# Gates with stacked weight halves, retention one strip earlier, and a residual scaled while it is turned

## The chip, the cores and the metric

The kernel runs on one core of one Trainium2 chip. The metric is the device time of one launch in microseconds (us); lower is better. A comparison of this kernel can tell about 0.2% (3.3 us) from no change.

## What is computed

One sequence of 512 tokens, 1024 features, passes two blocks, all in float32. The first block (convolution, sliding-window attention, memory attention, two feed-forward layers) is not touched by the change. The second block is one layer of this form:

```python
h = rms_norm(x, norm_pre)
proj = h @ w_in                       # 7320 columns, 24 of them are g_n
q_n, k_c, v_c, k_s, v_s, k_w, v_w, g_n, z_n, q_r, k_r, v_r, z_r, m_a, m_b = split(proj)
gate_n = (g_n + b_nsa_gate)           # sigmoid inside; three gates for each of 8 heads
o_a = nsa(q_n, k_c, v_c, k_s, v_s, k_w, v_w, gate_n)   # compressed + selected + window
y_a = (o_a * silu(z_n)) @ w_nsa_o
o_b = retention(q_r, k_r, v_r)        # 4 heads, decay mask, normalised by head
y_b = (o_b * silu(z_r)) @ w_ret_o
merged = sigmoid(m_a) * y_a + sigmoid(m_b) * y_b
x = x + rms_norm(merged @ w_out, norm_post)
```

The input `x` of this block is itself the first block's output after a final norm: the last residual times a gain per feature and a factor per token.

## The kernel before

Features lie on the partitions, the 512 tokens on the free axis. The work is a numbered series of *strips*, 0 to 262: strip n multiplies the activations by one slice of a weight matrix, 128 output features wide (24 for the gates), into one bank of PSUM. To keep float32 accuracy with the fast matmul format, every operand is split in a high and a low part, and a strip adds three products for each of its 8 slices of the inner dimension: high by high (L1767), low activation by high weight (L1768), high activation by low weight (L1769). A full strip is 24 matmuls of 512 columns; the strips of `w_nsa_o` (odd n from 216 to 230) have 4 slices and are 12.

For each strip, SyncE's queue loads the weights in `raw` (4 slots), ScalarE copies the high part to `w_hi` (L695), VectorE subtracts for the low part `w_lo` (L1072), two slots each, TensorE multiplies, and VectorE empties the bank (the "epilogue"). The semaphores `w_lo_ready`, `blk_done` and `lin_read` count these steps. Nothing is scheduled automatically: each engine runs its own `for n in range(N_SECOND, N_END)` and what it does at step n is written out by hand, so an engine's order is the order of the lines in that loop.

Beside the strips of the second block (184 on) lies the rest:

- Step 193: `spread(V_PRE)` (L1786) sends a factor per token across the partitions by a matmul, and ScalarE copies it to `acc2`. Strips 219 to 226 use it to scale `x` (L1682); from strip 231 on `x1_turn` (L2197) turns `x` so that tokens lie on the partitions, and VectorE copies it back (L1673).
- Strip 194 gives the 24 gate rows. ScalarE applies the sigmoid, TensorE turns it with four transposes at step 196 (L2269), VectorE copies `gate_n`. Then come the scores of the attention's second unit, `ns_scores_of(1)` (L2114), which also need `kw`, rotated by VectorE (L1434) and summed by GpSimd (L659). Step 195 begins with `ns_scores_of(0)`, which needs `ks`, made the same way, and goes on with `cmp_scores` (L2102).
- Retention, four heads h. `ret_scores(h)` (L2164), VectorE's `ret_mask(h)`, `ret_values(h)` (L2174), VectorE's `ret_statistics(h)`, GpSimd's power, VectorE's `ret_norm(h)` (L1561), `ret_turn(h)` (L2186), and the copies `ret_evac(h)`. A head takes one strip step for each of scores, values and turn, starting at `RT_FIRST` = 213. So the turn of head 2 stands at step 217 and that of head 3 at step 218, and what lies between the values of head 2 and its turn is the scores of head 3 and strip 216, which is one of the short ones.
- The decay table of the mask is loaded on ScalarE's queue at step `RT_FIRST - 1`, behind ScalarE's work of that step (L1055).
- Banks: `bank_of` puts strips 194 to 218 in bank 0, and from 219 on alternates 0 and 1, since banks 1 to 7 are used by attention and retention. A strip in the same bank as the one before waits for that one's epilogue.

Of the kernel before, what the change touches and what calls it, by code (L numbers as in the profile page):

```python
# [47 lines left out]
NREL = 383  # L48
COPIES = 16
# [53 lines left out]
def build(nc, a, out):  # L103
# [50 lines left out]
    gate_b = sb(rest, "gate_b", [24, 1])  # L154
# [67 lines left out]
    oa = at("oa", [P, GH, S], F32, g0 + 40 * K1)  # L222
    hidT = at("hidT", [2 * NCMP, 2, 256], F32, g0 + 16 * K1)
# [130 lines left out]
    gate_sig = sem("gate_sig")  # L354
# [58 lines left out]
    NS_FIRST, RT_FIRST = N_RET, N_ZN + 2  # L413
# [10 lines left out]
    def width(n):  # L424
        return 24 * KT if n == N_GATE else GH * P if N_MA <= n < N_ZR and (n - N_MA) % 2 else KT * P
# [71 lines left out]
    with nc.Block() as block:  # L497
# [3 lines left out]
        def _(sp):  # L501
# [19 lines left out]
            for dst, src in ((w2, "cmp_w2"), (masks, "masks"), (gate_b, "gate_b")):  # L521
                sp.dma_start(dst[:], a[src]).then_inc(small2_in, 16)
# [35 lines left out]
            load(N_GATE, N_GATE % RAW, a["w_gates"], 24 * KT)  # L558
# [123 lines left out]
        def _(act):  # L682
# [27 lines left out]
            def spread(v, dst, cols=S, bank=stat_bank):  # L710
                act.wait_ge(norm_spread, v + 1)
                act.activation(dst, ps[:, bank, 0:cols], ACT.Copy).then_inc(rstd_ready, 1)
# [263 lines left out]

            def gate_strip(n, func):
# [30 lines left out]
            for n in range(N_SECOND, N_END):  # L1008
# [6 lines left out]
                if n > N_SECOND:  # L1015
                    if not short(n):
                        epilogue(n - 1)
                    if n + 1 < N_END:
# [9 lines left out]
                if n == N_SECOND + 9:  # L1028
                    spread(V_PRE, acc2[:], bank=5)
# [11 lines left out]
                if n == N_RET:  # L1041
                    act.wait_ge(small2_in, 16 * 4)
                    act.wait_ge(lin_read, out_index(N_GATE) + 1)
                    act.activation(tmp[0:24, 2, :], tmp[0:24, 2, :], ACT.Sigmoid, bias=gate_b[:])\
                        .then_inc(gate_sig, 1)
# [10 lines left out]
                if RT_FIRST + 2 <= n < RT_FIRST + 2 + RH:  # L1056
                    ret_evac(n - RT_FIRST - 2)
# [8 lines left out]
        def _(dve):  # L1066
# [368 lines left out]

            def turn(n):
# [4 lines left out]
            def windows_of(i, g, odd):  # L1441
# [6 lines left out]
                dve.wait_ge(small2_in, 16 * 4)  # L1448
# [124 lines left out]
            def epilogue(n):  # L1573
# [5 lines left out]
                elif n == N_GATE:  # L1579
                    dve.wait_ge(blk_done, n + 1)  # L1580
                    dve.tensor_tensor(tmp[0:24, 2, :], ps[0:24, bank, :], rstd[0:24, :], ALU.mult)\
# [44 lines left out]
            for n in range(N_SECOND, N_END):  # L1626
# [4 lines left out]
                if n == N_RET + 1:  # L1631
                    dve.wait_ge(gate_mm, 1)
                    dve.tensor_copy(gate_n[:], ps[:, 6, 0:24 * TB].rearrange("p (b c) -> p b c", b=TB))\
                        .then_inc(gate_ready, 1)
# [44 lines left out]
                if N_MA + 4 <= n < N_MA + 4 + KT:  # L1679
                    k = n - N_MA - 4  # L1680
                    dve.wait_ge(rstd_ready, V_PRE + 1)
                    dve.scalar_tensor_tensor(x[:, k, :], x[:, k, :], gains[:, G_FINAL, k:k + 1], acc2[:],  # L1682
                                             ALU.mult, ALU.mult).then_inc(x1_ready, 1)
# [23 lines left out]
                if RT_FIRST + 2 <= n < RT_FIRST + 2 + RH:  # L1707
                    ret_evac(n - RT_FIRST - 2)
# [30 lines left out]
        def _(pe):  # L1739
# [43 lines left out]
            def spread(v, tiles=TB, bank=stat_bank):  # L1783
# [693 lines left out]
```

## Time and profile before

| | us |
|---|---|
| median of 3 runs | 1658.15 (1657.92 to 1658.49) |
| the profiled execution, its own time | 1657.95 |
| span of its trace | 1656.0 |
| TensorE busy in it | 1621.1 |
| VectorE, ScalarE, GpSimd busy | 872.4, 572.6, 139.4 |
| mean granted TensorE clock | 0.997 |

The profiled execution lies within 0.2 us of the median. Its time is 1.95 us longer than the span, and what a change takes from the span it takes from the time. "Busy" counts each matmul to the end of its pipeline, and neighbours overlap: a 512-column matmul is listed with about 0.39 us, but the next one starts 0.23 us later. So costs on TensorE are read from start to start.

### The profile page before, as it was taken

Reading aid. Unit: us, or ns where it says so; the run is one execution under the profiler, and the core shown is the slowest. Engines: PE = TensorE matmul, PEld = TensorE weight load, DVE = VectorE, ACT = ScalarE, POOL = GpSimd, SP = SyncE. Lnnn points to the kernel's source line nnn. Section 1 sums busy time; section 2 is a strip of 40 time slices with the busy share of each in tenths; the row PEclk is TensorE's granted clock in tenths of the full one; section 3 lists DMA queues with packets and bytes.
Section 4 is the critical chain, followed back from the end, with each engine's and each line's share of the span. In section 5 each row is a group of like instructions: output and inputs, shape, how many; then the busy total and the mean of one; then the engine's idle time right before and its main releaser. Section 6 shows DMA issues by size and latency. Waiting matters only on the chain.

```text
span 1656.0 us, 20546 instructions
## 1 busy us (share of the span) xinstructions
PE 1621.1 (98%) x7706; PEld 1299.1 (78%) x7706; DVE 872.4 (53%) x1174; ACT 572.6 (35%) x965; POOL 139.4 (8%) x123
## 2 busy tenths in 40 slices
PE   7999999999999999999999999999999999999997
PEld 6877888888888876678888888887677677888885
DVE  5566654444523466764444443337666655555443
ACT  5333432232222345543323323322355541233222
POOL 3100200000000000030000001113211101000001
PEclk9999999999999999999999999999999999999999
DMA  5322323222333331132322332252111111233231
GB/s 213 128 76 89 97 90 101 99 91 101 113 105 99 69 111 33 38 110 89 101 100 90 101 123 95 88 203 66 64 54 50 51 64 32 83 103 100 90 102 77
DMA packets 43246, 152.70 MB, mean 92 GB/s; under 512 B 5325, under 2 KB 8622, under 8 KB 42670
## 3 DMA queue, kind: packets, MB, share of 16 engines
q1 hardware_dynamic: 42114, 148.36, 27.1%
q10 hardware_dynamic: 1068, 3.47, 0.7%
q8 instruction: 42, 0.69, 0.2%
q14 instruction: 22, 0.18, 0.0%
HBM read 149.42 MB, written 2.39 MB: 92 GB/s over the span
## 4 chain that ended last, share of the span: by engine, by line
PE 58%; DVE 3%; issue 1%; ACT 0%; POOL 0%; DVEq 0%; ACTq 0%; POOLq 0%
PE ps L1767 16%; PE ps L1769 15%; PE ps L1768 15%; PE ps L2114 1%; PE ps L2128 1%; PE ps L2150 1%; PE ps L2174 1%; PE ps L2214 1%; PE ps L2213 1%; PE ps L2215 1%; PE ps L1942 1%; PE ps L2062 0%; PE ps L1974 0%; PE ps L2164 0%; PE ps L1959 0%
## 5 line engine op out<-in xcount | busy, mean ns | idle before, releaser
L1767 PE MATMUL ps<-a_hi,w_hi 128*128 128x512 f32 (+1 forms) x1368 | 544.7, 398 | 10.9 <-DVE a_lo L1077 8.6
L1769 PE MATMUL ps<-a_hi,w_lo 128*128 128x512 f32 (+1 forms) x1368 | 534.6, 391 | 0.0
L1768 PE MATMUL ps<-a_lo,w_hi 128*128 128x512 f32 (+1 forms) x1368 | 534.5, 391 | 0.0
L1072 DVE TENSOR_TENSOR w_lo<-raw,w_hi 128x1024 fp32r<-128x1024 f32 (+4 forms) x262 | 334.6, 1277 | 257.7 <-ACT w_hi L695 252.2
L695 ACT ACTIVATE w_hi<-raw 128x1024 fp32r<-128x1024 f32 (+4 forms) x262 | 274.7, 1048 | 313.7 <-PE ps L1769 289.0
L1767 PEld LDWEIGHTS ps<-a_hi,w_hi 128*128 128x128 f32 (+1 forms) x1368 | 257.0, 188 | 73.3 <-issue 17.0
L1769 PEld LDWEIGHTS ps<-a_hi,w_lo 128*128 128x128 f32 (+1 forms) x1368 | 256.9, 188 | 55.3
L1768 PEld LDWEIGHTS ps<-a_lo,w_hi 128*128 128x128 f32 (+1 forms) x1368 | 257.2, 188 | 52.4 <-issue 1.0
L1098 DVE TENSOR_TENSOR tmp<-ps,rstd 128x512 f32<-128x512 f32 x121 | 83.4, 691 | 182.6 <-PE ps L1769 172.4
L1767 PE MATMUL ps<-g_hi,w_hi 128*128 128x512 f32 x352 | 137.0, 389 | 0.0
L1768 PE MATMUL ps<-g_lo,w_hi 128*128 128x512 f32 x352 | 137.0, 389 | 0.0
L1769 PE MATMUL ps<-g_hi,w_lo 128*128 128x512 f32 x352 | 137.0, 389 | 0.0
L602 POOL TENSOR_TENSOR acc<-acc,sq 128x512 f32<-128x512 f32 (+1 forms) x40 | 52.2, 1306 | 537.8 <-ACT sq L704 535.9
L845 ACT ACTIVATE g_hi<-tmp 128x512 f32 (+1 forms) x44 | 27.8, 632 | 198.6 <-DVE tmp L1272 198.6
L1767 PEld LDWEIGHTS ps<-g_hi,w_hi 128*128 128x128 f32 x352 | 66.1, 188 | 13.8
L1769 PEld LDWEIGHTS ps<-g_hi,w_lo 128*128 128x128 f32 x352 | 66.1, 188 | 13.8
L1768 PEld LDWEIGHTS ps<-g_lo,w_hi 128*128 128x128 f32 x352 | 66.1, 188 | 13.6
L1111 DVE TENSOR_TENSOR x<-x,ps 128x512 f32<-128x512 f32 (+1 forms) x40 | 27.4, 686 | 87.8 <-PE ps L1769 87.8
L841 ACT ACTIVATE tmp<-tmp 128x512 f32<-128x512 f32 x44 | 27.8, 632 | 122.8 <-DVE tmp L1098 122.8
L1077 DVE SCALAR_TENSOR_TENSOR a_lo<-x,gains,a_hi 128x512 fp32r<-128x512 f32 (+1 forms) x40 | 38.5, 973 | 33.8 <-ACT a_hi L707 33.8
L1276 DVE TENSOR_TENSOR g_lo<-tmp,g_hi 128x512 f32 (+1 forms) x44 | 30.5, 692 | 38.8 <-ACT g_hi L845 38.8
L707 ACT ACTIVATE a_hi<-x,gains 128x512 fp32r<-128x512 f32 (+1 forms) x40 | 28.1, 714 | 59.0 <-DVE x L1111 55.6
(271 smaller groups left out, 1739.8 us busy)
## 6 DMA issues: line engine op xcount, KB each, us to landing
raw<-w SPq DMA_DIRECT2D x135, 512.0 KB, 3.4
raw<-w8b SPq DMA_DIRECT2D x70, 512.0 KB, 3.4
raw<-w_down SPq DMA_DIRECT2D x32, 704.0 KB, 4.0
w<-cmp_w SPq DMA_DIRECT2D x2, 2048.0 KB, 10.9
raw<-w_out_first SPq DMA_DIRECT2D x8, 320.0 KB, 2.9
raw<-w_nsa_o SPq DMA_DIRECT2D x8, 256.0 KB, 2.6
out<-o_t SPq DMA_DIRECT2D x4, 512.0 KB, 3.2
bias<-rel_scratch SPq DMA_DIRECT2D x8, 192.0 KB, 7.1
```

What stands on the lines that cost most here:

```text
L602: pool.tensor_tensor(acc[:, 0:cols], acc[:, 0:cols], sq[:, k % 2, 0:cols], ALU.add).then_inc(acc_ready, 1)
L695: act.activation(w_hi[:, slot, 0:w], raw[:, raw_slot, 0:w], ACT.Copy)\
L707: act.activation(a_hi[:, k, :], x[:, k, :], ACT.Copy, scale=gains[:, g, bass.ds(k, 1)])\
L841: act.activation(tmp[:, 2 * j, :], tmp[:, 2 * j, :], ACT.Silu).then_inc(silu_ready, 1)
L845: act.activation(g_hi[:, m, :], tmp[:, 2 * j + 1, :], ACT.Copy).then_inc(g_hi_ready, 1)
L1072: dve.tensor_tensor(w_lo[:, slot, 0:w], raw[:, raw_slot, 0:w], w_hi[:, slot, 0:w].bitcast(F32), ALU.subtract).then_inc(w_lo_ready, 1)
L1077: dve.scalar_tensor_tensor(a_lo[:, k, :], x[:, k, :], gains[:, g, bass.ds(k, 1)], a_hi[:, k, :].bitcast(F32), ALU.mult, ALU.subtract)\
L1098: ins = dve.tensor_tensor(dst, ps[:, bank, :], rstd[:], ALU.mult)
L1276: dve.tensor_tensor(g_lo[:, m, :], tmp[:, 2 * j + 1, :], g_hi[:, m, :].bitcast(F32), ALU.subtract)\
L1767: pe.matmul(o, wh, a_h, start=start and at == 0, stop=False)
L1768: pe.matmul(o, wh, a_l, start=False, stop=False)
L1769: ins = pe.matmul(o, wl, a_h, start=False, stop=stop and at == kt - 1)
```

## The change

Three things are changed, and what they need around them.

**Gates.** The gate weights are padded from 24 to 32 columns. High and low halves lie side by side for each slice (`w_hi` holds both, 64 columns), so strip 194 has two matmuls for each slice, `both` by `a_hi` and `both` by `a_lo`, with 64 output rows: 32 of the high weight and 32 of the low. A matmul with a stacked unit matrix (`gate_rows`, 64 by 24) turns the tile and adds the two halves, after one with a row of ones has put the bias in the bank. These matmuls stand at step 195, between the first attention scores and `cmp_scores`, and ScalarE's sigmoid reads the result out of PSUM at once.

**Retention.** `RT_FIRST` is 212, so each of the first three heads is one step earlier. `RET_TURNS` puts the turn of head 3 at step 218, where it was. Strip 217 goes to bank 2, so strips 216 and 217 run one behind the other, and VectorE makes the low weights of strip 217 ahead of head 3's statistics. The decay table is issued one step earlier.

**Residual.** The spread of `V_PRE`, its diagonal and its copy are gone. `x` is scaled by the gain alone, and the factor per token is multiplied in when `x` is read back turned.

```diff
-    NS_FIRST, RT_FIRST = N_RET, N_ZN + 2
+    NS_FIRST, RT_FIRST = N_RET, N_ZN + 1
+    RET_TURNS = {**{RT_FIRST + 2 + h: h for h in range(RH - 1)}, RT_FIRST + 6: RH - 1}
...
-            return 0 if n < RT_FIRST + 6 else n % 2
+            return 2 if n == N_MA + 2 else 0 if n < N_MA + 4 else n % 2
...
+                    sp.dma_start(gate_rows[:], a["gate_rows"]).then_inc(gate_in, 16)
+                    sp.dma_start(gate_b[:], a["gate_b"]).then_inc(gate_in, 16)
...
-                if n == N_SECOND + 9:
-                    spread(V_PRE, acc2[:], bank=5)
...
-                    act.activation(tmp[0:24, 2, :], tmp[0:24, 2, :], ACT.Sigmoid, bias=gate_b[:])\
-                        .then_inc(gate_sig, 1)
+                    act.wait_ge(gate_mm, 1)
+                    act.activation(gate_n[:], ps[:, 6, 0:24 * TB].rearrange("p (b c) -> p b c", b=TB), ACT.Sigmoid)\
+                        .then_inc(gate_ready, 1)
...
-                if RT_FIRST + 2 <= n < RT_FIRST + 2 + RH:
-                    ret_evac(n - RT_FIRST - 2)
+                if n in RET_TURNS:
+                    ret_evac(RET_TURNS[n])
...
+                if n == N_MA + 1:
+                    split(n + 1, width(n + 1))
                 if RT_FIRST + 1 <= n < RT_FIRST + 1 + RH:
                     ret_statistics(n - RT_FIRST - 1)
-                if N_SECOND < n < N_END - 1:
+                if n + 1 == N_GATE:
+                    gate_split()
+                elif N_SECOND < n < N_END - 1 and n != N_MA + 1:
                     split(n + 1, width(n + 1))
...
-                if n == N_SECOND + 8:
-                    dve.wait_ge(norm_spread, V_LAST + 1)
-                    diagonal(V_PRE)
...
-                    dve.tensor_copy(x[:, k, :], ps[:, 2 + k % 2, :]).then_inc(x1_turned, 1)
+                    dve.tensor_tensor(x[:, k, :].rearrange("p (b f) -> p b f", b=TB),
+                                      ps[:, 2 + k % 2, :].rearrange("p (b f) -> p b f", b=TB),
+                                      rs[:].unsqueeze(2).to_broadcast([P, TB, P]), ALU.mult).then_inc(x1_turned, 1)
...
-                    dve.scalar_tensor_tensor(x[:, k, :], x[:, k, :], gains[:, G_FINAL, k:k + 1], acc2[:],
-                                             ALU.mult, ALU.mult).then_inc(x1_ready, 1)
+                    dve.tensor_scalar(x[:, k, :], x[:, k, :], gains[:, G_FINAL, k:k + 1], None, ALU.mult)\
+                        .then_inc(x1_ready, 1)
...
+            def gates_of(n):
+
+                slot, bank = n % 2, bank_of(n)
+                pe.wait_ge(w_lo_ready, n + 1)
+                for k in range(KT):
+                    both = w_hi[:, slot, 2 * GW * k:2 * GW * (k + 1)]
+                    pe.matmul(ps[0:2 * GW, bank, :], both, a_hi[:, k, :], start=k == 0, stop=False)
+                    ins = pe.matmul(ps[0:2 * GW, bank, :], both, a_lo[:, k, :], start=False, stop=k == KT - 1)
+                ins.then_inc(blk_done, 1)
+
+            def gate_rows_of():
+
+                pe.wait_ge(lin_read, out_index(N_GATE) + 1)
+                pe.wait_ge(gate_in, 16 * 2)
+                bank_read(N_SECOND + 3)
+                pe.matmul(ps[:, 6, 0:24 * TB], ones[0:1, :], gate_b[:], start=True, stop=False)
+                for b in range(TB):
+                    ins = pe.matmul(ps[:, 6, 24 * b:24 * b + 24], tmp[0:2 * GW, 2, b * P:(b + 1) * P],
+                                    gate_rows[:], start=False, stop=b == TB - 1)
+                ins.then_inc(gate_mm, 1)
...
                     u = n - 1 - NS_FIRST
                     if u == 0:
                         pe.wait_ge(gate_ready, 1)
+                        bank_read(N_SECOND + 9)
                         ns_scores_of(1)
...
-                    pe.wait_ge(lin_read, out_index(N_GATE) + 1)
+                    pe.wait_ge(lin_read, out_index(N_GATE))
...
                     ns_scores_of(0)
+                    gate_rows_of()
                     cmp_scores()
...
                 if n == RT_FIRST:
                     pe.wait_ge(ns_exp, GH * NS)
+                if n == RT_FIRST + 1:
                     pe.wait_ge(oa_ready, TB)
+                if n == RT_FIRST + 2:
                     bank_read(N_ZN - 1)
...
+                if n == N_MA + 2:
+                    pe.wait_ge(rt_att, TB * RH)
```

Two places show how the order moves. The line numbers of the changed kernel are those of its own file, some 20 higher.

VectorE around strips 216 and 217, before: `BN_STATS` is head 2's statistics, the third row the low weights of strip 217, `att` the mask of head 3, `on` the norm of head 2, `ob` its copy after the turn of head 1, `merged` the epilogue of strip 216.

```order
L1547 BN_STATS bn_81<-ps 128x6 x4
L1550 BN_AGGR bn_82<-bn_81 128x2 x4
L1552 TENSOR_SCALAR bn_82<-bn_82 128x4
L1072 TENSOR_TENSOR w_lo<-raw,w_hi 128x1024
L1537 TENSOR_TENSOR att<-ps,decay 128x512
...
L1561 TENSOR_SCALAR on<-ps,bn_82 128x256 x4
L1566 COPY ob_152<-ps 128x512
L1613 TENSOR_TENSOR merged<-tmp,ps 128x512
L1547 BN_STATS bn_81<-ps 128x6 x4
```

The same place in the changed kernel; here `BN_STATS` is head 3's statistics.

```order
L1111 TENSOR_TENSOR tmp<-ps,rstd 128x512
L1085 TENSOR_TENSOR w_lo<-raw,w_hi 128x1024
L1568 BN_STATS bn_80<-ps 128x6 x4
L1571 BN_AGGR bn_81<-bn_80 128x2 x4
L1573 TENSOR_SCALAR bn_81<-bn_81 128x4
L1582 TENSOR_SCALAR on<-ps,bn_81 128x256 x4
L1587 COPY ob_154<-ps 128x512
L1634 TENSOR_TENSOR merged<-tmp,ps 128x512
L1085 TENSOR_TENSOR w_lo<-raw,w_hi 128x512
```

Low weights of strip 217 now stand ahead of the statistics, no mask lies between statistics and norm, and the epilogue of strip 216 has moved behind the last norm.

TensorE in steps 195 and 196 of the changed kernel, from the masks that end `ns_scores_of(0)` to the second scores:

```order
L2137 MATMUL ps<-masks 128x128 x4
L2235 MATMUL ps<-gate_b,ones 128x96
L2237 MATMUL ps<-gate_rows,tmp 128x24 x4
L2117 MATMUL ps<-masks 128x496
L2122 MATMUL ps<-kc,qn 128x62 x8
...
L1789 MATMUL ps<-a_hi,w_lo 128x512
L2134 MATMUL ps<-kw,qn 128x128 x4
```

Before, the two gate rows were not there, and the four transposes L2269 stood between strip 195 and the second scores.

## Rows read from the trace of the kernel before

**Rows 1.** Page, part 1: engine, busy us (share of span), instructions.

```profile
PE 1621.1 (98%) x7706; PEld 1299.1 (78%) x7706; DVE 872.4 (53%) x1174; ACT 572.6 (35%) x965; POOL 139.4 (8%) x123
```

**Rows 2.** Stages: start:end, length, busy by engine, granted clock, DMA share, GB/s.

```profile
1354.00:1397.00 43.00, 43.00 (x196) 34.69 (x195) 27.07 (x66) 10.14 (x14) 5.21 (x3) 1.00 0.14 46
1401.00:1406.60 5.60, 5.60 (x23) 4.73 (x21) 0.00 (x0) 0.60 (x1) 0.00 (x0) 0.74 0.00 0
```

**Rows 3.** TensorE's timeline, strips 211 to 218: start, us, instruction, [idle, releaser].

```profile
1348.41 0.60 PE L2043 MATMUL ps<-ident,t 128*128 128x128 f32 x4
1349.35 0.50 PE L1767 MATMUL ps<-a_hi,w_hi 128*128 128x512 f32 x1 [0.35 <-DVE tmp L1098]
...
1374.51 1.03 PE L2186 MATMUL ps<-ident,on 128*128 128x128 f32 x8
1375.38 0.81 PE L2174 MATMUL ps<-vr,att 128*128 128x256 f32 x3
...
1379.70 2.32 PE L2164 MATMUL ps<-qr,kr 128*128 128x512 f32 x8
1381.78 0.48 PE L1767 MATMUL ps<-a_hi,w_hi 128*128 128x512 f32 x1
...
1387.34 0.92 PE L2186 MATMUL ps<-ident,on 128*128 128x128 f32 x7
...
1399.87 1.37 PE L2186 MATMUL ps<-ident,on 128*128 128x128 f32 x8 [2.27 <-DVE on L1561]
...
1406.58 0.58 PE L1767 MATMUL ps<-a_hi,w_hi 128*128 128x512 f32 x1
...
1413.79 0.47 PE L1767 MATMUL ps<-ya_hi,w_hi 128*128 128x512 f32 x1
```

**Rows 4.** VectorE's timeline in retention: heads 1 (copy of head 0) and 2.

```profile
1385.72 0.68 DVE L1566 COPY ob<-ps 128x512 f32<-128x512 f32 x1
...
1392.73 1.42 DVE L1547 BATCH_NORM_STATS2 bn<-ps 128x6 f32<-128x256 f32 x4 [4.50 <-PE ps L2174]
...
1394.55 1.22 DVE L1072 TENSOR_TENSOR w_lo<-raw,w_hi 128x1024 fp32r<-128x1024 f32 x1
...
1397.28 1.89 DVE L1561 TENSOR_SCALAR on<-ps,bn 128x256 f32<-128x256 f32 x4
```

**Rows 5.** ScalarE's timeline, last attention copy; then a DMA issue: KB, us to landing.

```profile
1344.58 0.60 ACT L969 ACTIVATE oa<-ps 128x512 f32<-128x512 f32 x1 [4.07 <-PE ps L2156]
...
decay<-decay ACTq DMA_DIRECT2D x1, 1024.0 KB, 4.8
```

**Rows 6.** TensorE's timeline, spread and strip 193, strip 194, steps 195 and 196.

```profile
1157.41 1.02 PE L1786 MATMUL ps<-diag,ones 128*128 128x512 f32 x2
1158.36 0.46 PE L2072 MATMUL ps<-ident,hidT 62*128 62x62 f32 x4
...
1165.40 0.42 PE L1767 MATMUL ps<-a_hi,w_hi 128*24 128x512 f32 x1
...
1170.74 0.39 PE L1769 MATMUL ps<-a_hi,w_lo 128*24 128x512 f32 x1
1171.90 0.72 PE L2114 MATMUL ps<-ks,qn 64*128 64x128 f32 x8 [0.77 <-DVE tmp L1581]
...
1173.00 1.89 PE L2102 MATMUL ps<-kc,qn 128*128 128x62 f32 x16
...
1182.00 0.39 PE L1769 MATMUL ps<-a_hi,w_lo 128*128 128x512 f32 x1
1182.54 0.39 PE L2269 MATMUL ps<-ident,tmp 24*128 24x24 f32 x4
1183.28 0.71 PE L2114 MATMUL ps<-kw,qn 64*128 64x128 f32 x8 [0.35 <-DVE gate_n L1633]
```

**Rows 7.** GpSimd's timeline: the sums that end `ks` and `kw`.

```profile
1168.41 1.30 POOL L659 TENSOR_TENSOR ks<-ks,t 128x512 f32<-128x512 f32 x1 [5.78 <-DVE t L1434]
...
1181.11 1.28 POOL L659 TENSOR_TENSOR kw<-kw,t 128x512 f32<-128x512 f32 x1 [10.15 <-DVE t L1434]
```

More of the change, by code:

```diff
@@ L424, in width @@
     def width(n):
-        return 24 * KT if n == N_GATE else GH * P if N_MA <= n < N_ZR and (n - N_MA) % 2 else KT * P
+        return GW * KT if n == N_GATE else GH * P if N_MA <= n < N_ZR and (n - N_MA) % 2 else KT * P
     ROPE = {N_SECOND: (0, kcr[:]), **{N_SECOND + 4 + t: (0, qn[:, t, :]) for t in range(GH)},
@@ L520, in _ @@
             sp.dma_start(sinks[:], a["sinks"].partition_broadcast(P)).then_inc(small_in, 16)
-            for dst, src in ((w2, "cmp_w2"), (masks, "masks"), (gate_b, "gate_b")):
+            for dst, src in ((w2, "cmp_w2"), (masks, "masks")):
                 sp.dma_start(dst[:], a[src]).then_inc(small2_in, 16)
@@ L708, in operand, with spread @@
                     .then_inc(a_hi_ready, 1)
-            def spread(v, dst, cols=S, bank=stat_bank):
+            def spread(v, dst, cols=S):
                 act.wait_ge(norm_spread, v + 1)
-                act.activation(dst, ps[:, bank, 0:cols], ACT.Copy).then_inc(rstd_ready, 1)
+                act.activation(dst, ps[:, stat_bank, 0:cols], ACT.Copy).then_inc(rstd_ready, 1)
             def residual(k, q, v, g, slot, first=False):
@@ L1580, in epilogue @@
                     dve.wait_ge(blk_done, n + 1)
-                    dve.tensor_tensor(tmp[0:24, 2, :], ps[0:24, bank, :], rstd[0:24, :], ALU.mult)\
+                    dve.tensor_tensor(tmp[0:2 * GW, 2, :], ps[0:2 * GW, bank, :], rstd[0:2 * GW, :], ALU.mult)\
                         .then_inc(lin_read, 1)
@@ L1781, in sums, with spread @@
                 ins.then_inc(norm_sum, 1)
-            def spread(v, tiles=TB, bank=stat_bank):
+            def spread(v, tiles=TB):
                 pe.wait_ge(norm_diag, v + 1)
-                pe.matmul(ps[:, bank, 0:tiles * P], ones[:],
+                pe.matmul(ps[:, stat_bank, 0:tiles * P], ones[:],
                           diag[:, 0:tiles, :].rearrange("p b t -> p (b t)"),
@@ L2261, in _ @@
                 if n == N_SECOND + 4:
-                    pe.wait_ge(small2_in, 16 * 4)
+                    pe.wait_ge(small2_in, 16 * 3)
                 if NS_FIRST + 2 <= n <= NS_FIRST + NS:
                     ns_values(n - 2 - NS_FIRST)
-                if n == N_RET + 1:
-                    pe.wait_ge(gate_sig, 1)
-                    bank_read(N_SECOND + 9)
-                    for b in range(TB):
-                        ins = pe.transpose(ps[:, 6, 24 * b:24 * b + 24], tmp[0:24, 2, b * P:(b + 1) * P],
-                                           ident[0:24, 0:24])
-                    ins.then_inc(gate_mm, 1)
                 if NS_FIRST < n <= NS_FIRST + NS:
@@ L2300, in _ @@
                 if n == N_SECOND + 9:
-                    bank_read(N_SECOND + 2)
-                    spread(V_PRE, bank=5)
                     hidden_turn()
@@ L2328, in _ @@
                     strip(n, a_hi, a_lo, bank_of(n), ready=(a_lo_ready, 4 * KT) if n == N_SECOND else None,
-                          rows=24 if n == N_GATE else P,
                           aside=(lambda k, n=n: beside_ns(n, k)) if NS_FIRST < n <= NS_FIRST + NS else None)
@@ L2438 @@
                                strips(z_r), mb_ret, w["w_out_2"].reshape(KT, P, D)]),
-        "w_gates": g_n.reshape(KT, P, 24).transpose(1, 0, 2).reshape(P, KT * 24),
+        "w_gates": np.pad(g_n.reshape(KT, P, 24), ((0, 0), (0, 0), (0, GW - 24))).transpose(1, 0, 2)
+                     .reshape(P, KT * GW),
+        "gate_rows": np.concatenate([np.eye(GW, 24, dtype=np.float32)] * 2),
         "w_nsa_o": strips(w["w_nsa_o_2"][pairs_n]),
```

47 lines of the change are left out of this document (30 added, 17 removed).

## The prediction

> **What bounds the kernel now.** The engine shares come first: TensorE is busy for 1621.1 of 1656.0 us, VectorE for 53% of the span [rows 1]. So almost nothing is gained by making another engine shorter; time can come from TensorE alone, as matmuls that go or as waits that go. The list of TensorE's waits in the second block is short, and its timeline shows where they are. I read that timeline from start to start of neighbouring groups, since the listed durations overlap.
>
> In retention, [rows 3] give the clean price of each piece: eight turn transposes 1374.51 to 1375.38, 0.87 us; the values of a head 1375.38 to 1379.70, 4.32; the scores 1379.70 to 1381.78, 2.08; a full strip 1381.78 to 1387.34, 5.56, and so 2.78 for a short one. Up to 1387.34 no step of the heads is late. Then the turn of head 2 comes at 1399.87 after a wait of 2.27 us for VectorE's norm, and even the matmuls behind it are slow: from 1399.87 to 1406.58 a turn and the values take 6.71 us instead of 0.87 + 4.32 = 5.19. The granted clock explains it: it is 1.00 over the 43 us before and 0.74 from 1401.0 to 1406.6 [rows 2], a mean of the levels 2.4 and 1.2 GHz, right after the 2.27 us in which TensorE stood. The wait costs its length and 1.5 us behind it.
>
> The page "TensorE: Matmul & The Clock Gate" of the Trainium skill says (HAM oscillation — how this bites in real kernels) that an idle TensorE falls back to half its clock; the trace agrees, 0.74 after the wait against 1.00 ahead of it.
>
> In front of the attention, the chain that makes `ks` and `kw` (VectorE's rotation, then GpSimd's sum) ends near the moment when TensorE wants it [rows 6, 7]; here a gain on TensorE can turn into a wait for GpSimd, so it must be counted step by step.
>
> **Retention: what moves.** From the turn of head 1 at 1387.34 to strip 218 at 1413.79 lie 26.45 us [rows 3]. The work in it is turn, values, scores, short strip, turn, values, full strip, turn: 0.87 + 4.32 + 2.08 + 2.78 + 0.87 + 4.32 + 5.56 + 0.87 = 21.67. So 4.78 us are lost, waits and slow clock together. In the changed order the same pieces stand, but after the values of head 2 come scores 3 and a full strip (2.08 + 5.56 = 7.64), and after the values of head 3 a short strip and then a full one with no wait between (2.78 + 5.56 = 8.34). Does VectorE make it?
>
> - Head 2: in [rows 4] its statistics start at 1392.73 and its norm ends at 1397.28 + 1.89 = 1399.17, 6.4 us later, and the start is some 0.2 behind the values; 6.7 in all against 7.64. It even has half a strip's low weights less to make there (1.22 for a full strip).
> - Head 1: its turn needs the copy of head 0, which ends at 1385.72 + 0.68 = 1386.40, 0.94 ahead of the turn at 1387.34. The low weights made in that step were those of short strip 216; in the new order they are those of strip 215, a full one, and half of 1.22 is 0.5 to 0.6 more. Margin 0.4. This is the tightest place.
> - Head 3: neither low weights nor mask lie between statistics and norm, 1397.28 - 1394.55 = 2.7 less: 4.0. GpSimd's power, until now hidden beside them, may give back as much as that again; I bound it at 5.8. Against 8.34 there is room.
> - Strip 218, in bank 0 behind 216, needs copy, epilogue and low weights behind that norm: each about the 0.68 of a 512-column copy [rows 4], so 5.8 + 2.0 = 7.8 at most, against 8.34 + 0.87 = 9.21. Strip 217 in bank 2 needs nobody's epilogue, and its low weights are made ahead of the statistics; were they behind, TensorE would wait for them, since a short strip leaves 2.78.
> - The decay table: issued now behind ScalarE's last attention copy, 1344.58 + 0.60, and landing 4.8 us later [rows 5], at 1350. The values of head 0 come when turn (0.4), scores and strip 212 are through, 1348.41 + 0.4 + 2.08 + 5.56 = 1356.4, and the masks ahead of them take 2.7 - 1.2 = 1.5, so the table is wanted by 1354.9. Hidden, with near 5 us to spare.
>
> So all of the 4.78 should go. At strip 212 a little more: the turn's four transposes and a wait for strip 211's epilogue take 1349.35 - 1348.41 = 0.94, 0.35 of it listed as wait [rows 3]; now the scores of head 0 stand in that gap. I take 0.4. Retention: 5.2 us. With no wait left, the clock has no reason to fall.
>
> **Gates and spread.** From [rows 6]:
>
> - The spread goes: 1158.36 - 1157.41 = 0.95. Its diagonal on VectorE and its copy on ScalarE were beside strips and cost nothing.
> - Strip 194: 24 matmuls, 23 intervals from 1165.40 to 1170.74, 0.232 each. A matmul's pace hangs on its 512 columns: 24 output rows already cost as much as 128, so 64 will. Eight fewer: 1.86.
> - The wait before `ns_scores_of(0)`: TensorE was free at 1170.97 and began at 1171.90, 0.93, for the epilogue of strip 194. It no longer waits for that, but for `ks`: the sum ends at 1168.41 + 1.30 = 1169.71 [rows 7], and moves ahead only by the spread's 0.95, to 1168.76. TensorE comes at 1170.97 - 0.95 - 1.86 = 1168.16. A wait of 0.7 with the signal's delay. Gain 0.2: a part of what strip 194 gives is kept only because the old wait was as long.
> - Added: the bias and four gate matmuls. They are float32 and take two passes each, ten in all. The nearest row with 128 weight columns and few moving ones is `kc` by `qn`: 16 passes in 1.89 us, 0.16 of it the tail that overlaps (0.39 listed against 0.23 from start to start), so 1.73, 0.108 each. 10 x 0.108 = 1.08. The bound below: the four 24-row transposes of L2269 take 0.39 with the tail of the last, some 0.08 each, so 0.8. I take 1.08, since it is the same kind of pass. They need strip 194's epilogue, which lies beside `ns_scores_of(0)` (1.1 us, 1171.90 to 1173.00, with the first mask matmul).
> - The old transposes go: from 1182.00 + 0.23 to 1183.28 lay 1.05 us of wait, transposes, wait. What is late next is `kw`: its sum ends at 1181.11 + 1.28 = 1182.39 [rows 7], 0.16 behind the end of strip 195, and its chain hangs on `cmp_scores` as strip 195 does, so both move together. With the signal 0.26. Gain 0.79.
>
> Sum: 0.95 + 1.86 + 0.2 - 1.08 + 0.79 = 2.7 us.
>
> The same page of the Trainium skill (Step-by-step: what each phase is for) has it that loading weights takes time by the number of columns, whatever the rows. By that rule the 64-row gate loads cost like the 128-row loads of `kc` by `qn`, and the time is the one forecast; by the 24-row transposes it would be 0.3 lower.
>
> **Edits at nothing.** Scaling `x` and reading it back turned are done beside strips of 5.6 us on an engine that is half idle [rows 1]; a copy of that size out of PSUM takes 0.68 [rows 4], and were the multiplication double that, each of the eight would still lie beside its own strip. Two small loads more on SyncE's queue stand 60 us ahead of their use. ScalarE's sigmoid on 96 columns comes out of PSUM while `cmp_scores` run; ScalarE changes its function table there as before.
>
> **Sum.** The profiled execution: 1657.95 - 5.2 - 2.7 = 1650.05. It stood 0.2 below the median of the runs, so against the median 1658.15 the forecast is 1650.2 (1650.25 rounded down): 0.5% faster. What no other place gives back is told by [rows 1]: TensorE is the bound throughout, the loads and low weights run ahead.
>
> **The rivals.**
>
> - *Retention is late elsewhere.* The margin of 0.4 at head 1's turn is gone, or ScalarE and GpSimd add to the norms, and one or two turns wait 0.5 to 1 us, perhaps with a piece of slow clock. For it: margins of 0.4 and 0.9 are read from one execution. Against: such waits would be short, and the 0.35 at strip 212 did not lower the clock of the 43 us behind it [rows 2, 3]. Time 1651 to 1652.7. 12%.
> - *The reorder gains nothing:* the wait of 2.27 us only moves, from the turn of head 2 to that of head 3 or to strip 218, and takes the clock down there too. VectorE would have to need 11 us from statistics to the epilogue of strip 216, where the rows give at most 7.8. Time 1658.15 - 2.7 - 0.4 = 1655.0, which is within 0.2%. 4%.
> - *Slower:* the decay table. If it lands not 4.8 us after its issue but much later, VectorE's first mask waits, TensorE's `ret_values(0)` behind it, and the clock falls (1.5 us). The table is wanted by 1354.9; the time passes the old one by 0.2% when waits and clock cost 7.9 + 3.3 = 11.2 us, so when the wait is 9.7 us and it lands at about 1364.6, 19 us after issue, four times what it took. At a wait of 10.3 the time is 1650.2 + 10.3 + 1.5 = 1662. 1%; and 1% for some other wait of that size.
> - *The gates cost less than counted:* the ten passes at 0.08 and `ks` ready as TensorE comes, since VectorE is rid of the diagonal. Time 1649.2. Within the likeliest case's range.
>
> **How the numbers follow.** The forecast, 1649.0 to 1651, has 82%; late elsewhere 12%; nothing from the reorder 4%; slower 2%. The range reaches from 1649.0 (cheap gate passes, the `ks` wait of 0.7 gone) to 1652.6 (a late turn or two) and leaves out some 10 to 15%. A comparison of this kernel can tell about 0.2%, 3.3 us, so faster means below 1654.8: 93%; within: 5%; slower: 2%.
>
> **What would show it.** Right: the turns of heads 2 and 3 with no listed wait and a granted clock of 1.00 from strip 212 to 219; strip 218 about 60 us behind the turn that opens step 212, where it was 65.4; strip 194 in 3.7 us; ten passes in about 1.1 us at step 195; `ns_scores_of(0)` waiting some 0.7 for GpSimd's `ks`, `ns_scores_of(1)` some 0.3 for `kw`. Wrong: a wait above 1 us at any turn, at strip 218 or at `ret_values(0)`, a clock below 1.00 in retention, or gate passes that take 2 us. The forecast fails most easily if VectorE's chain after head 0 is longer than the rows say, since three heads then follow one another at that spacing.

## The result

The changed kernel took 1654.06 us in the median of 15 runs (1649.57 to 1656.87), beside 1658.02 for the kernel before in as many runs on the same chip (1656.46 to 1659.39). The ratio is 0.9968 with a 95% interval of 0.9960 to 0.9977. So it is faster, by 0.3% where 0.5% was forecast, and 1654.06 lies outside the range of 1649.0 to 1652.6.

The runs tell more than their median. They are not spread round one value: four took 1649.6 to 1649.7, three 1651.2 to 1651.4, five 1654.1 to 1655.0, three 1655.6 to 1656.9. The profiled execution is one of the third group, 1654.30 us with a span of 1652.5. The kernel before isn't one value either: over all runs on record here it took 1656.1 to 1660.2. The forecast of 1650.2 lies near the fastest group, and what follows is the search for what the others lose.

**Retention in the profile after.** TensorE's timeline from the last strip ahead of retention to strip 218; lines stand 20 further down than before, so L2206 is the turn. These rows answer to [rows 3].

```profile
1350.98 0.60 PE L2063 MATMUL ps<-ident,t 128*128 128x128 f32 x4
...
1370.98 1.03 PE L2206 MATMUL ps<-ident,on 128*128 128x128 f32 x8
...
1383.81 1.03 PE L2206 MATMUL ps<-ident,on 128*128 128x128 f32 x8
...
1396.63 1.04 PE L2206 MATMUL ps<-ident,on 128*128 128x128 f32 x8
...
1410.02 1.03 PE L2206 MATMUL ps<-ident,on 128*128 128x128 f32 x8
1410.81 0.48 PE L1787 MATMUL ps<-ya_hi,w_hi 128*128 128x512 f32 x1
```

No row carries a wait in brackets, nor does any row left out between them. The table of windows has a granted clock of 1.00 over all of it (the columns are the stretch, its length, then the busy time of TensorE, its weight loads, VectorE, ScalarE and GpSimd, the clock, the DMA share and GB/s):

```profile
1348.00:1411.00 63.00, 63.00 (x295) 51.67 (x294) 40.19 (x94) 15.23 (x21) 6.22 (x4) 1.00 0.17 54
```

From the turn that opens step 212 to strip 218 it was 1413.79 - 1348.41 = 65.38 us; now it is 1410.81 - 1350.98 = 59.83. That is 5.55 gained, where 5.2 was forecast.

**The front in the profile after.** The same timeline from the passes of the compressed keys to strip 196. L2226 and L2227 are the stacked gate matmuls, L2134 the scores of a unit, L2235 and L2237 the bias and the gate rows, L2122 the compressed scores, L1787 a strip. These rows answer to [rows 6].

```profile
1163.61 0.43 PE L2104 MATMUL ps<-hid,w 128*64 128x31 f32 x8
...
1164.53 0.45 PE L2226 MATMUL ps<-a_hi,w_hi 128*64 128x512 f32 x1
...
1168.03 0.40 PE L2227 MATMUL ps<-a_lo,w_hi 128*64 128x512 f32 x1
1169.09 0.72 PE L2134 MATMUL ps<-ks,qn 64*128 64x128 f32 x8 [0.66 <-POOL ks L664]
...
1170.07 0.46 PE L2235 MATMUL ps<-gate_b,ones 1*128 1x96 f32 x2
1170.46 1.07 PE L2237 MATMUL ps<-gate_rows,tmp 64*128 64x24 f32 x8
1171.46 0.39 PE L2117 MATMUL ps<-masks 128*128 128x496 bf16 x1
1171.68 3.42 PE L2122 MATMUL ps<-kc,qn 128*128 128x62 f32 x16
1174.89 0.62 PE L2117 MATMUL ps<-masks 128*128 128x496 bf16 x1
1175.31 3.51 PE L2122 MATMUL ps<-kc,qn 128*128 128x62 f32 x16
1178.58 0.77 PE L1787 MATMUL ps<-a_hi,w_hi 128*128 128x512 f32 x1
...
1185.85 0.72 PE L2134 MATMUL ps<-kw,qn 64*128 64x128 f32 x8
```

Down to 1171.46 it goes nearly as forecast: strip 194 takes 15 intervals in 3.50 us, 0.233 each, and the wait for `ks` is 0.66. Then the same sixteen passes (a *pass* is one trip of moving columns through TensorE; a float32 matmul of few columns is listed as two) that took 1.89 in [rows 6] take 3.42 and 3.51, with no wait beside them. The windows of the same trace say why:

```profile
1164.40:1168.30 3.90, 3.90 (x20) 2.11 (x17) 3.21 (x8) 0.43 (x1) 0.75 (x1) 1.00 0.24 67
1169.10:1171.00 1.90, 1.90 (x19) 1.58 (x19) 1.43 (x2) 1.77 (x2) 0.96 (x1) 1.00 0.06 19
1171.00:1174.00 3.00, 3.00 (x18) 2.94 (x18) 0.75 (x2) 2.41 (x7) 0.00 (x0) 0.63 0.52 168
1174.00:1178.50 4.50, 4.50 (x23) 4.42 (x22) 0.00 (x0) 0.63 (x4) 0.00 (x0) 0.50 0.01 5
1178.50:1182.00 3.50, 3.50 (x10) 2.82 (x10) 3.07 (x7) 0.34 (x1) 0.00 (x0) 0.50 0.00 0
1182.00:1185.50 3.50, 3.50 (x16) 2.86 (x16) 2.77 (x5) 1.39 (x3) 1.29 (x1) 1.00 0.00 0
```

The granted clock drops from 1.00 to 0.50, from 2.4 to 1.2 GHz, and stays there until 1182. TensorE is listed as busy for every microsecond of it. What it did before the drop is a wait of 0.66 and then *thin* passes (24 to 128 moving columns behind each load of 128 weight columns) and one mask pass of 496; among the thin ones are the ten that the change adds. The strips on either side are *dense*: matmuls of 512 columns, one behind the other.

One length serves to compare kernels from here on, the **front**: from the first pass of the compressed keys (`hid,w`) to the first scores on `kw`. In this profile it is 1185.85 - 1163.61 = 22.24. Before it was 1183.28 - 1164.47 = 18.81, by [rows 6] and this row of TensorE's timeline before:

```profile
1164.47 0.43 PE L2084 MATMUL ps<-hid,w 128*64 128x31 f32 x8
```

### The profile page after: what moved, and what is told of

The parts are those of the page before. It is cut to its first block, busy times and chain, and to the rows that moved or that the text cites. A ratio compares the mean times of both kernels' runs of the same rounds, so it can differ in the third digit from the quotient of the medians.

```text
span 1652.5 us, 20534 instructions
## 1 busy us (share of the span) xinstructions
PE 1621.4 (98%) x7702; PEld 1300.6 (79%) x7702; DVE 870.9 (53%) x1172; ACT 571.3 (35%) x964; POOL 138.9 (8%) x123
## 4 chain that ended last, share of the span: by engine, by line
PE 56%; issue 2%; DVE 2%; POOL 1%; ACT 0%; DVEq 0%; POOLq 0%; ACTq 0%
PE ps L1787 15%; PE ps L1789 15%; PE ps L1788 15%; PE ps L2134 1%; PE ps L2148 1%; PE ps L2170 1%; PE ps L2194 1%; PE ps L2255 1%; PE ps L2254 1%; PE ps L2256 1%; PE ps L2184 1%; PE ps L1962 1%; PE ps L1994 0%; POOL qn L659 0%; POOL qn L664 0%
## 5 line engine op out<-in xcount | busy, mean ns | idle before, releaser
L1787 PE MATMUL ps<-a_hi,w_hi 128*128 128x512 f32 x1360 | 541.5, 398 | 11.3 <-DVE a_lo L1090 8.6
L1789 PE MATMUL ps<-a_hi,w_lo 128*128 128x512 f32 x1360 | 531.0, 390 | 0.0
L1788 PE MATMUL ps<-a_lo,w_hi 128*128 128x512 f32 x1360 | 530.8, 390 | 0.0
L1787 PEld LDWEIGHTS ps<-a_hi,w_hi 128*128 128x128 f32 x1360 | 256.1, 188 | 73.9 <-issue 16.6
L1789 PEld LDWEIGHTS ps<-a_hi,w_lo 128*128 128x128 f32 x1360 | 256.0, 188 | 54.6
L1788 PEld LDWEIGHTS ps<-a_lo,w_hi 128*128 128x128 f32 x1360 | 256.4, 189 | 51.4 <-issue 1.0
L1787 PE MATMUL ps<-g_hi,w_hi 128*128 128x512 f32 x352 | 136.9, 389 | 0.0
L1787 PEld LDWEIGHTS ps<-g_hi,w_hi 128*128 128x128 f32 x352 | 66.1, 188 | 13.7
```

The costliest lines, as they stand in the source:

```text
L1787: pe.matmul(o, wh, a_h, start=start and at == 0, stop=False)
L1788: pe.matmul(o, wh, a_l, start=False, stop=False)
L1789: ins = pe.matmul(o, wl, a_h, start=False, stop=stop and at == kt - 1)
```

## The experiments

Theory A: the ten added passes lengthen the row of thin passes between strips 194 and 195, and in many executions, not in all, the clock falls in it. Rivals: B, the front without the spread does this by itself; C, the shorter strip 194 has its part; D, the loss is in retention; E, the gate passes are a bad kind by themselves. Each kernel was timed in at least five runs beside the kernel before, whose median lay between 1658.0 and 1658.4. Five runs are few where a kernel has several times: 9 of the 20 runs of the changed kernel lose nothing in the front, so five such runs in a row would come by luck alone in some 2% of cases (0.45 to the fifth power). One such kernel is a hint; below there are four without such a loss: without the gate rows, with them inside strip 195, with eight redundant matmuls, and the last one.

**The changed kernel again**, unaltered.

> The changed kernel once more, unaltered, to see whether its time is one number or several. Theory A (the thin passes ahead of strip 195, which the ten gate passes lengthen, let the clock fall to 1.2 GHz in some executions and not in others): times between 1649.6 and 1656.9 again, in steps rather than round one value; and where the profile has the mask and key passes of the compressed scores at 1.00, its time is near 1650, where it has them at 0.50, near 1654. Rival D (what is missing was lost in the retention): the compressed scores read alike in this profile and in the first, and the retention differs.

1653.96 (1649.79, 1651.80, 1653.96, 1654.19, 1654.36). Its profile is of 1654.19 us and again has the slow passes, with a front of 1185.76 - 1163.56 = 22.20; the clock drops a little later:

```profile
1171.00:1174.00 3.00, 3.00 (x21) 2.94 (x21) 0.69 (x2) 2.46 (x7) 0.00 (x0) 0.73 0.54 162
1174.00:1178.50 4.50, 4.50 (x21) 4.36 (x21) 0.26 (x1) 0.58 (x4) 0.00 (x0) 0.50 0.02 8
```

Of the 20 runs of this kernel 11 took 1653.9 or more. No profile was taken of one of the others.

**Retention alone**, on the kernel before. These are the first lines of the edit; the order of the work and the waits of the retention part follow, as in the full change:

```diff
-    NS_FIRST, RT_FIRST = N_RET, N_ZN + 2
+    NS_FIRST, RT_FIRST = N_RET, N_ZN + 1
+    RET_TURNS = {**{RT_FIRST + 2 + h: h for h in range(RH - 1)}, RT_FIRST + 6: RH - 1}
...
-            return 0 if n < RT_FIRST + 6 else n % 2
+            return 2 if n == N_MA + 2 else 0 if n < N_MA + 4 else n % 2
...
```

> The kernel before with the retention's part of the change alone (first retention strip 212, bank 2 for strip 217, the last turn one strip later, the split of strip 217 ahead). Theory A: the retention part is whole, 1658.0 - 5.2 = 1652.8, with runs as close together as those of the kernel before (within 1.5), and the compressed scores at clock 1.00. Rival D (the spread or the missing 3.9 comes from the retention): above 1654, or a spread of 5 or more.

1652.67 (1652.00 to 1653.81), 5.4 under the kernel before, with a front of 18.81 as before. This row of its timeline opens strip 218:

```profile
1407.94 0.47 PE L1770 MATMUL ps<-ya_hi,w_hi 128*128 128x512 f32 x1
```

It stands 59.85 us behind the turn at 1348.09, in the changed kernel 59.83. The runs spread over 1.8, a little more than the 1.5 expected, and all lie below 1654. D falls: what is missing isn't lost in retention. The gain of 5.4 is one of medians; between the fastest runs (1652.0 and 1656.1) it is 4.1. No execution of the kernel before near 1656.1 was profiled. The mean granted clock of those executions is 0.998, where the others have 0.995 to 0.997, so they may be executions without the slow clock behind the turn of head 2; that isn't shown.

**Gates alone**, the same edit undone in the changed kernel.

> The changed kernel with the retention's part undone: gates with stacked weight, and no norm spread in strip 193. Theory A: 2.7 less than before where the clock holds (1655.3), some 5 more than that where it falls (1660), so a median between 1657 and 1660 and a spread of 4 or more. Rival D: 1655.3 and close together.

1658.59 (1655.19 to 1660.88, 12 runs), ratio 1.0001 (0.9992 to 1.0010): this half of the change gives nothing in the median. Its fastest run is 2.9 under the median of the kernel before, near the forecast gain of 2.7, but only 0.9 under that kernel's fastest run. Its profile, of 1658.25 us, has a front of 20.62 and the drop:

```profile
1171.00:1174.00 3.00, 3.00 (x24) 2.94 (x24) 0.79 (x2) 2.36 (x7) 0.00 (x0) 0.83 0.53 164
1174.00:1178.50 4.50, 4.50 (x20) 4.30 (x19) 0.65 (x2) 0.68 (x4) 0.00 (x0) 0.50 0.02 7
```

**Without the gate rows.** Only the bias reaches the sigmoid, so this kernel leaves the gates' own values out of its output:

```diff
-                for b in range(TB):
-                    ins = pe.matmul(ps[:, 6, 24 * b:24 * b + 24], tmp[0:2 * GW, 2, b * P:(b + 1) * P],
-                                    gate_rows[:], start=False, stop=b == TB - 1)
...
```

> The changed kernel without the four matmuls that sum the high and low half of the gates and turn them; the bias alone goes to the sigmoid, so the gates' values are left out of the output. Theory A: the thin stretch is 1.0 shorter and the clock holds in most executions: 1648.5 to 1649.5, close together, the compressed scores in 3.9. Rival B (any order of the work ahead of strip 195 without the spread has this fall; the gate passes have no part in it): still several values up to 1656, and 0.50 in the compressed scores.

1650.39 (1648.71 to 1650.51). Eight passes less in one place, 1.0 us of work by their row, and the median falls by 3.7. The passes of the compressed scores are back at their old price:

```profile
1172.40 1.89 PE L2122 MATMUL ps<-kc,qn 128*128 128x62 f32 x16
```

Strip 194 is as short here and the spread as absent, so B falls: the two are not enough by themselves. Whether the missing spread has a part beside the gate passes was not tried; no kernel put it back. The median lies 0.9 over the expectation; the row on the clock at 30 us, under *what else the runs showed*, accounts for it.

**The gate passes inside strip 195**, the same instructions behind the compressed scores and the strip's first three matmuls:

```diff
                     ns_scores_of(0)
-                    gate_rows_of()
                     cmp_scores()
...
-                          aside=(lambda k, n=n: beside_ns(n, k)) if NS_FIRST < n <= NS_FIRST + NS else None)
+                          aside=(lambda k, n=n: beside_ns(n, k)) if NS_FIRST < n <= NS_FIRST + NS
+                          else (lambda k: gate_rows_of() if k == 0 else None) if n == NS_FIRST else None)
```

> The changed kernel with the ten gate passes moved by one strip slice: behind the first three of the 24 matmuls of strip 195 instead of ahead of the compressed scores. Same instructions, same count. Theory A (the passes lengthen the stretch of thin work, and it is that stretch that lets the clock fall): the compressed scores at clock 1.00 in 3.9, and 1649.6 to 1651.4 in nearly all runs. Rival B (the short strip 194 alone, or the missing spread, sets it off): still 1654 or more in half the runs. Rival E (these passes are a bad kind by themselves, wherever they stand): the clock falls behind them, within strip 195.

1651.08 (1649.48 to 1651.34), a front of 1182.71 - 1165.23 = 17.48, and nothing lost in it:

```profile
1165.23 0.43 PE L2104 MATMUL ps<-hid,w 128*64 128x31 f32 x8
...
1171.81 1.89 PE L2122 MATMUL ps<-kc,qn 128*128 128x62 f32 x16
1173.53 0.39 PE L2117 MATMUL ps<-masks 128*128 128x496 bf16 x1
1173.76 1.89 PE L2122 MATMUL ps<-kc,qn 128*128 128x62 f32 x16
1176.34 0.46 PE L2235 MATMUL ps<-gate_b,ones 1*128 1x96 f32 x2
1176.72 1.07 PE L2237 MATMUL ps<-gate_rows,tmp 64*128 64x24 f32 x8
...
1182.71 0.71 PE L2134 MATMUL ps<-kw,qn 64*128 64x128 f32 x8
```

The clock is 1.00 in all windows from 1164 to 1185. With the same passes at another place the median is 3 us lower, so E falls. 17.48 is the *clean* front of these instructions, with the clock at 1.00, in this order; 22.24 - 17.48 = 4.8 is then about what the slow clock took in the first profile. (Two estimates for the order of the changed kernel agree: 17.57, further below, gives 4.7, and its spans are 1652.5 in the profiled run and 1647.8 in the fastest, also 4.7 apart.)

**The gate passes last**, behind the compressed scores and directly ahead of strip 195.

> The changed kernel with the ten gate passes behind the 34 passes of the compressed scores instead of ahead of them, directly before strip 195: the stretch of thin work is as long, and its order another. Theory A (its length counts): several values again, 1649.6 to 1657. Rival E (passes with 24 moving columns right after the wait for the rotation start it): the clock holds, 1649.6 to 1651.4.

1652.48 (1651.31 to 1653.51), a front of 18.95. The row of thin passes is as long as in the changed kernel, and the clock still falls, but late in it, so that mostly strip 195 pays:

```profile
1175.00:1177.00 2.00, 2.00 (x17) 1.79 (x15) 1.35 (x3) 0.00 (x0) 0.00 (x0) 0.93 0.25 100
1177.00:1179.00 2.00, 2.00 (x6) 1.61 (x6) 1.97 (x5) 1.88 (x4) 0.00 (x0) 0.50 0.00 0
```

The loss in the front is 18.95 - 17.48 = 1.5 instead of 4.8. The clock does not hold, as E had it. A expected several values up to 1657, and this missed too: the runs are closer together, and none is of the fastest group. So the order has a part, in how much is lost. The profiled run lost another 1.6 near its start, at 30 us (see *what else the runs showed*), so the median isn't a measure of the front alone.

**The gate passes twice.**

> The changed kernel with the ten gate passes issued twice (the second set writes the same values over the first). Theory A: the passes themselves cost 1.4 more, and the clock now falls in every execution: no run under 1655, median 1656 to 1659. Rival B: 1.4 more in each of the values seen, 1651.0 to 1658.3, the fastest again near 1651.

1657.05 (1655.71 to 1658.87, 11 runs), a front of 25.17. No run is fast any more, as expected, and ten passes worth 1.4 us cost 3.0 in the median. The clock now falls within the second set:

```profile
1170.61 1.07 PE L2238 MATMUL ps<-gate_rows,tmp 64*128 64x24 f32 x8
...
1171.99 1.67 PE L2238 MATMUL ps<-gate_rows,tmp 64*128 64x24 f32 x8
```

**Eight redundant dense matmuls ahead of strip 194**, and **three of them**:

```diff
+                for again in range(8):
+                    pe.matmul(ps[0:2 * GW, bank, :], w_hi[:, slot, 0:2 * GW], a_hi[:, 0, :], start=True, stop=True)
                 for k in range(KT):
```

> The changed kernel with eight redundant matmuls of 512 columns ahead of strip 194's sixteen (their sum is overwritten), so that this strip is as long as before: 24 passes. Price of the passes 8 x 0.228 = 1.8, less what of the 0.66 wait for the rotated keys they don't move. Theory A alone (only what stands between the strips counts): several values as for the changed kernel, each 1.8 later, 1651.4 to 1658. Rival C (the shorter run of dense work ahead has its part): the clock holds at the compressed scores, 1651.4 to 1653 in nearly all runs.

> The changed kernel with three redundant matmuls of 512 columns ahead of strip 194's sixteen, 3 x 0.228 = 0.68, as much as TensorE waited for the rotated keys behind the strip (0.66): no more time, the wait is filled with passes of a kind that keeps TensorE at work. If the fall needs both the wait and the thin passes: clock 1.00 at the compressed scores and 1649.6 to 1651.5. If only what TensorE does in thin passes counts and the wait has no part: several values up to 1657 as in the changed kernel.

With eight: 1650.79 (1650.58 to 1652.46), 3.3 faster than the changed kernel although it does more; ten gate passes, all in their old place, and the compressed scores at 1.89. Its front is 18.68. The padding moves `ns_scores_of(0)` from 1169.09 to 1170.20, by 1.11, less than its own 1.8, as it swallowed the wait for `ks`; so the clean front in this order, without it, is 18.68 - 1.11 = 17.57:

```profile
1163.61 0.43 PE L2104 MATMUL ps<-hid,w 128*64 128x31 f32 x8
...
1170.20 0.72 PE L2134 MATMUL ps<-ks,qn 64*128 64x128 f32 x8
...
1182.29 0.72 PE L2134 MATMUL ps<-kw,qn 64*128 64x128 f32 x8
```

```profile
1171.00:1174.00 3.00, 3.00 (x27) 2.74 (x25) 1.83 (x2) 2.95 (x4) 0.00 (x0) 1.00 0.14 14
1174.00:1178.50 4.50, 4.50 (x33) 4.12 (x32) 1.76 (x4) 1.80 (x9) 0.00 (x0) 1.00 0.28 107
```

With three, no wait either: 1651.11 (1649.41 to 1652.87). Two of five runs are of the fastest group; the profiled one, of 1652.87 us, has the fall, a front of 20.62:

```profile
1169.28 0.71 PE L2134 MATMUL ps<-ks,qn 64*128 64x128 f32 x8
...
1171.87 2.15 PE L2122 MATMUL ps<-kc,qn 128*128 128x62 f32 x16
1173.81 0.62 PE L2117 MATMUL ps<-masks 128*128 128x496 bf16 x1
1174.23 3.51 PE L2122 MATMUL ps<-kc,qn 128*128 128x62 f32 x16
```

So the wait isn't needed for the fall: here no idle time stands ahead of it. C holds as a part of the cause, beside A, by five runs with eight matmuls and their one profile: what TensorE did in strip 194 counts with what it does behind it. The padding also moves the thin row by 1.1 us, and no run moves the row without adding or removing work.

**The compressed scores first**, twice, and a third version with the wait moved. The first has compressed scores, unit 0, gate passes; the second has the gate passes inside strip 195 besides.

> The changed kernel with another order ahead of strip 195: compressed scores, scores of unit 0, gate passes. The rotated keys are then awaited behind 34 passes and not ahead of them, so the wait of 0.66 goes, with nothing in its place; the thin passes are all there in one row. If the wait has a part in the fall: 1648.9 to 1650.6, clock 1.00. If the thin passes alone do it: like the order with the gate passes last (1651.3 to 1653.5), less 0.66: 1650.6 to 1652.9, with a clock near 0.5 at the start of strip 195.

> A version meant to beat both kernels: compressed scores first, then the scores of unit 0, and the gate passes behind the first three matmuls of strip 195. Takes away the 0.66 wait and breaks the thin stretch with three matmuls of 512 columns. All theories: clock 1.00 here, 0.66 under the kernel with the gate passes inside the strip alone (1649.5 to 1651.3): 1648.9 to 1650.7. If the later scores of unit 0 hold up VectorE's maxima and through them strip 196, up to 1 more.

1651.25 (1649.48 to 1653.12) and 1650.38 (1649.81 to 1652.29); the profiled runs, 1649.48 and 1649.81, have the clock at 1.00 in the front. Neither did what it was meant to do: the wait for GpSimd's `ks` stayed, 0.61, since the wait for the rotated `ks` stands in the code ahead of whichever passes come first. Moving it as well, with the gate passes inside strip 195, gives the last kernel. Against the changed kernel:

```diff
-                    bank_read(N_SECOND + 8)
                     bank_read(N_SECOND + 2)
-                    ns_scores_of(0)
-                    gate_rows_of()
                     cmp_scores()
+                    bank_read(N_SECOND + 8)
+                    ns_scores_of(0)
...
```

> The last version once more with the wait for the rotated keys moved as well: it stood ahead of the first of the thin passes, whichever that was, and so the wait of 0.61 stayed in the two kernels with the compressed scores first. Here it stands behind the compressed scores, which need only the compressed keys (copied by 1167.8, values by 1168.1 in the changed kernel's time). TensorE then has some 0.4 to 0.6 less to wait: 1649.0 with clock 1.00 throughout, 1650.7 where the clock falls at 30 to 34 us, outside the change; the compressed scores start within 0.3 of strip 194's end. If the thin stretch is too long even so: some runs up to 1653.

1649.78 (1648.88 to 1650.79), ratio 0.9950 (0.9936 to 0.9964) to the kernel before, and 4.3 under the changed kernel's median; the slowest of the five runs, 1650.79, lies 3.3 under that median. The passes follow strip 194 at once, and the front is 1180.56 - 1163.63 = 16.93:

```profile
1168.05 0.40 PE L2227 MATMUL ps<-a_lo,w_hi 128*64 128x512 f32 x1
1168.48 0.38 PE L2117 MATMUL ps<-masks 128*128 128x496 bf16 x1
1168.70 1.89 PE L2122 MATMUL ps<-kc,qn 128*128 128x62 f32 x16
...
1174.58 1.07 PE L2237 MATMUL ps<-gate_rows,tmp 64*128 64x24 f32 x8
...
1180.56 0.71 PE L2134 MATMUL ps<-kw,qn 64*128 64x128 f32 x8
```

## Why the prediction was wrong, step by step

The step that failed is the price of the front: "10 x 0.108 = 1.08" for the gate passes, with the 34 passes and the strip behind them taken as unchanged, at a clock of 1.00. In more than half of the runs the clock fell to 1.2 GHz there, which cost 4.7 to 4.8 us where it was profiled.

- **Retention**: right, in each head. No wait at the turns of heads 2 and 3, none at strip 218, the clock at 1.00; 5.55 us in the profile and 5.4 in the runs of that part alone, against 5.2. The rivals on retention (late turns, a moved wait, the decay table) did not happen in either profile.
- **Spread, strip 194, wait for `ks`**: the compressed keys start 1164.47 - 1163.61 = 0.86 earlier (0.95 forecast), a stacked matmul takes 0.233 (0.232), the wait is 0.66 (0.7). The short wait for `kw` is there too when the front is clean: with eight redundant matmuls `ns_scores_of(1)` starts 0.50 behind the start of the strip's last matmul, and 0.32 where nothing is waited for, so 0.2 where 0.26 was forecast.
- **The gate passes**: their own length was forecast a little too low: from the start at 1170.07 to 1171.46 it is 1.39, and 0.1 of gap stands ahead, so 0.4 more than forecast; the forecast for the rest of the front was 1.86 + 0.2 - 1.08 + 0.79 = 1.77 and the clean front gives 18.81 - 17.57 = 1.24. The large part is not their length. They were priced as if the 34 passes behind them kept their time, which the prediction read at a clock of 1.00 and took as fixed. The clock was watched in retention alone, where it had fallen before. That it might fall in the front, where the one profile before had it at 1.00, got no rival and no chance; the sentence "with no wait left, the clock has no reason to fall" was said of retention, and it looked for the reason in waits only; three redundant matmuls took the wait in the front away, and the clock still fell. The fall costs 4.7 to 4.8 where it happens early in the row of thin passes, and by the times it happens in 11 of 20 runs.
- **Sum**: 1650.2 lies among the times of the kernel with a clean front: 1649.6 to 1651.4, seven of the first fifteen runs. The median lies among the others, and both profiles of runs at 1654 have the slow passes. That the fastest group is only 0.6 off is in part luck: retention gave 0.35 more than forecast and the end of the kernel 0.75 that nobody had counted, against 0.1 less from the spread and 0.5 less from the rest of the front.
- **Unforeseen on the other side**: from the last matmul to the end of the span it was 1656.0 - 1643.92 = 12.08 and is 1652.5 - 1641.17 = 11.33, 0.75 less. Retention alone has 1650.1 - 1638.04 = 12.06, the gates alone 1656.5 - 1645.14 = 11.36, so it came with the other half of the change. The time lies behind VectorE's last instruction: 4.05 us to the end of the span before, 3.30 after. Why was not tried.

The Trainium skill, in "TensorE: Matmul & The Clock Gate" (HAM oscillation — how this bites in real kernels), tells of the clock falling in waits between short groups of matmuls, and advises for a thin dimension to do more slices in a row before waiting, or to pad it to 512. The runs agree with it in part. No run here pads the thin passes; eight redundant dense matmuls ahead of them made the kernel 3.3 us faster. But the wait isn't what the fall needs here: with three such matmuls it was gone, and the clock still fell, to 0.50. The same page notes (Part 1: The HAM clock gate) that the number of matmuls that a kernel runs at the lower clock at its start varies between its runs. In the middle of this kernel it varied too: from 1171 to 1174 the clock was 0.63 in one profile of the changed kernel and 0.73 in the other, and by the times of its fastest runs it holds in those.

What stays open: what decides from one execution to the next whether the clock falls. The runs change how often and how late it falls; they don't show the rule. Open too is how much of the loss belongs to the added passes, how much to the shorter strip 194 and how much to the missing spread.

## What to carry to other kernels

A pass added to a row of thin passes costs its own time and may cost the clock of what stands behind it; in the first profile it came back only after some 3.3 us of the next strip. So price the added pass together with the whole row and the strip ahead of it. A row that holds the clock today shows no margin in its profile: try new thin work behind a few dense matmuls, which cost nothing here, and take the time of several runs, since one profile shows one of the outcomes. When a gain comes only in some runs, sort the runs before looking for a mean effect.

## What else the runs showed

**The clock can fall while TensorE is listed busy without a gap.** In [rows 2, 3] it fell behind an idle time of 2.27 us; in the front of the kernel with three redundant matmuls it fell with no wait at all ahead of it.

**A second place of the same kind, outside the change.** In some executions the clock also falls at the program's start. The kernel with the gate passes inside the strip was profiled at 1651.08 us and has this window:

```profile
30.00:34.00 4.00, 4.00 (x12) 3.08 (x11) 2.78 (x6) 0.24 (x1) 1.50 (x2) 0.60 0.49 151
```

In the changed kernel's profile the same window has 1.00:

```profile
30.00:34.00 4.00, 4.00 (x19) 3.31 (x18) 2.78 (x6) 0.25 (x1) 1.50 (x2) 1.00 0.51 154
```

The first one's compressed keys start at 1165.23 instead of 1163.61, 1.6 us later, which is near the distance from 1649.5 to 1651.1 among its own runs. In the changed kernel it can account for one of the three runs of 1651.2 to 1651.4, with a span of 1649.7 where the fastest have 1647.8, and, on top of the fall in the front, for the group up to 1656.9 (1652.5 + 1.6 = 1654.1, and the spans are 1653.8 to 1654.4). The other two of the three have spans of only 1648.6 and 1648.8, and 0.8 us more than usual outside the span; what that is, no run shows. The kernel without gate rows was profiled with the early fall too, at 1650.39 with a clock of 0.64, and has a run at 1648.71; so was the kernel with the gate passes last, with 0.59.

**Redundant work can pay**: 8 x 0.228 = 1.8 us of matmuls whose sum is thrown away, 1.1 of it visible, and still 3.3 us less in the median. Cheaper was another order: the last kernel adds nothing and is 4.3 under the changed one.
